# A weight ring of five raw buffers and four one-shot buffers, changed to a ring of nine

## Chip, cores and metric

The kernel runs on all 8 cores of one Trainium2 chip. The metric is the time of the slowest core in microseconds (us). Each core computes 64 of the 512 tokens (and two tokens of halo) and reads all the weights itself; the cores exchange nothing.

## What is computed

Two decoder layers in float32: layer 0 mixes tokens with latent attention, layer 1 with a gated short convolution. After each mixer comes a gated embedding. Cut to the stages that matter here:

```python
# layer 0
y = mla_mixer(rmsnorm(h), a_w_in, a_w_q_up, a_w_kv_up, ..., a_w_out)      # "ckv cq gate q kv", then "aout"
h = h + y
h = h + sigmoid(h @ ple_w_gate[0] + b) * rmsnorm(p[0] @ ple_w_proj[0])    # "ple0", "e0"
# layer 1
z = rmsnorm(h) @ b_w_in                                                  # 2048 x 8192, "conv"
b_gate, c_gate, hid, gate = split(z, 4)
y = (silu(gate) * b_gate * conv3(c_gate * hid)) @ b_w_out                # "bout"
h = h + y
h = h + sigmoid(h @ ple_w_gate[1] + b) * rmsnorm(p[1] @ ple_w_proj[1])    # "ple1", "e1"
```

## The kernel before

All weights pass in slots of up to 1 MB (128 x 2048 floats): the sync engine (SP) issues one DMA per slot into a raw buffer, ScalarE (L882) rounds the slot to `w_hi`, VectorE (L1170) writes the rest to `w_lo`, and TensorE multiplies with both. The split buffers `w_hi` and `w_lo` form a ring of three; the raw buffers form a ring of five. A load waits until the slot that held its buffer before has been split (`weights_split`). Slots `aout` 3 to 6 (`EARLY`) go to four more raw buffers, `early_a` and `early_b`, which lie over attention memory that is dead by then. Each of the four is loaded once, ahead of its use, and afterwards tensors of the later stages lie in that memory. All later slots use the ring of five. The stages after attention are `aout`, `ple0`, `conv`, `bout` and `ple1`, 16, 16, 64, 16 and 16 slots, with two slots of `e1` ahead of `bout`.

Of the kernel before, what the change touches and what calls it, by code (L numbers as in the profile page):

```python
# [19 lines left out]
F32 = mybir.dt.float32  # L20
F32R = mybir.dt.float32r
# [6 lines left out]
P = 128  # L28
D = 2048
T = 512  # L30
KT = D // P
TT = T // P
TAPS = 3
HALO = TAPS - 1
OWN = T // CORES
TOK = OWN + HALO
# [4 lines left out]
GROUP = 4  # L41
GROUPS = HEADS // GROUP
LORA = 512
LT = LORA // P
# [8 lines left out]
CHUNK = 512  # L53
CHUNKS = D // CHUNK
PER = CHUNK // P
SLOT = 2048
KPS = SLOT // CHUNK
SPC = KT // KPS
RAW = 5
RING = 3  # L60
KINDS = 4

EARLY_GAP = 4 * (2 * T + 2 * TT * TOK + 3 * HEADS * TOK + 2 * TT * GROUP * TOK + 2 * T + 2 * T + 2 * TT * TOK + CHUNK)
QCOLS = 2 * QKH

# [13 lines left out]
EARLY = {FIRST["aout"] + RAW - 2 + n: RAW + n for n in range(4)}  # L79
RAW_BUFFER, RAW_LOADS, RAW_BEFORE, _last = [], [], [], {}  # L80
for _s in range(SLOTS):
    _b = EARLY.get(_s, (_s - sum(e < _s for e in EARLY)) % RAW)
    RAW_BEFORE.append(_last.get(_b))
    RAW_BUFFER.append(_b)
    RAW_LOADS.append(RAW_BUFFER.count(_b))
    _last[_b] = _s
# [124 lines left out]
def build(nc, A, out):  # L211
    ctx = ExitStack()
    with ctx:
        def sb(name, shape, dt=F32, stack=ctx):
            return stack.enter_context(nc.sbuf_tensor(name, shape, dt))
# [4 lines left out]
        def overlay(name, *variants):  # L220

            made, most = {}, 0
            for variant in variants:
                size = 0
                with ExitStack() as stack:
                    for n, *kind in variant:
                        if n == "gap":
                            sb(f"{name}_gap{size}_{len(made)}", [P, kind[0] // 4], stack=stack)
                            size += kind[0]
                        else:  # L230
                            made[n] = sb(n, kind[0], kind[1], stack)
                            size += 4 * int(np.prod(kind[0][1:]))
                most = max(most, size)
            sb(name, [P, most // 4])
            return made
# [6 lines left out]
        B = overlay(  # L242
            "stage_region",
            [("x_hi", [P, KT, T], F32R), ("x_lo", [P, KT, T], F32R), ("x_raw", [P, X_RING, T], F32),
             ("angle", [P, 4, TT * HALF], F32), ("total", [P, T], F32), ("p_raw", [P, 2, PLE_KT, TOK], F32),
             ("mask", [P, T], F32)],
            [("c_hi", [P, TT, LORA], F32R), ("c_lo", [P, TT, LORA], F32R), ("cT_hi", [P, LT, T], F32R),
             ("cT_lo", [P, LT, T], F32R), ("kr_hi", [P, T], F32R), ("kr_lo", [P, T], F32R),
             ("cqT_hi", [P, LT, TOK], F32R), ("cqT_lo", [P, LT, TOK], F32R),
             ("qn_hi", [P, HEADS, TOK], F32R), ("qn_lo", [P, HEADS, TOK], F32R), ("q_both", [P, HEADS, TOK], F32R),  # L250
# [6 lines left out]
             ("r_lo", [P, 2 * TT, TOK], F32R), ("y_nat", [P, CHUNK], F32),  # L257
             ("kT_hi", [P, K_RING, T], F32R), ("kT_lo", [P, K_RING, T], F32R)],
            [("nat", [P, 2, CHUNK], F32), ("h1", [P, KT, TOK], F32), ("h1_hi", [P, KT, TOK], F32R),
             ("conv_out", [P, PER, OWN], F32), ("gate_T", [P, PER, OWN], F32), ("sigmoid", [P, PER, TOK], F32), ("gap", 736),  # L260
             ("u_both", [P, KT, 2 * OWN], F32R), ("yc_both", [P, KT, 2 * OWN], F32R),
             ("e_nat", [P, D], F32), ("h1_lo", [P, KT, TOK], F32R), ("eT", [P, KT, TOK], F32),
             ("h2", [P, KT, TOK], F32), ("u_hi", [P, KT, TOK], F32R), ("u_lo", [P, KT, TOK], F32R),
             ("h3", [P, KT, OWN], F32), ("work", [P, 4, PER, TOK], F32), ("gate_c", [P, CHUNK], F32),
             ("t_nat", [P, CHUNK], F32), ("out_sb", [P, 2, PER, OWN], F32), ("h2_sq", [P, KT, TOK], F32)],

            [("gap", 4 * 2 * TT * LORA), ("early_a", [P, 2, SLOT], F32), ("gap", EARLY_GAP), ("early_b", [P, 2, SLOT], F32)])
        N = overlay("c_region", [("c_nat", [P, TT, CKV], F32)],
                    [("oc_hi", [P, LT, GROUP * TOK], F32R), ("oc_lo", [P, LT, GROUP * TOK], F32R)])
        O = overlay("own_region", [("xo_hi", [P, KT, TOK], F32R), ("xo_lo", [P, KT, TOK], F32R)],  # L270
                    [("yT_hi", [P, KT, TOK], F32R), ("yT_lo", [P, KT, TOK], F32R)])
        x_own = sb("x_own", [P, KT, TOK])
        gates = sb("gates", [P, D])
        squares = sb("squares", [P, 2, T])
        cols = sb("cols", [P, NCOLS])
        p_hi, p_lo = sb("p_hi", [P, 2, PLE_KT, TOK], F32R), sb("p_lo", [P, 2, PLE_KT, TOK], F32R)
# [26 lines left out]
        xo_hi, xo_lo, yT_hi, yT_lo = O["xo_hi"], O["xo_lo"], O["yT_hi"], O["yT_lo"]  # L303
        c_nat, oc_hi, oc_lo = N["c_nat"], N["oc_hi"], N["oc_lo"]
# [3 lines left out]
        pT_hi, pT_lo, kT_hi, kT_lo = (B[n] for n in ("pT_hi", "pT_lo", "kT_hi", "kT_lo"))  # L308
        scores, r_wide, r_hi, r_lo = (B[n] for n in ("scores", "r_wide", "r_hi", "r_lo"))
        nat, h1, h1_hi, h1_lo, e_nat, eT = (B[n] for n in ("nat", "h1", "h1_hi", "h1_lo", "e_nat", "eT"))  # L310
        h2, u_hi, u_lo, u_both, yc_both = (B[n] for n in ("h2", "u_hi", "u_lo", "u_both", "yc_both"))

        h3, h3_both, sigmoid = B["h3"], u_both, B["sigmoid"]
        work, gate_c, t_nat = (B[n] for n in ("work", "gate_c", "t_nat"))
        conv_out, gate_T, out_sb, h2_sq = (B[n] for n in ("conv_out", "gate_T", "out_sb", "h2_sq"))

        banks = ctx.enter_context(nc.psum_tensor("banks", [P, 8, 512], F32))
        K_BANK, SUMS_BANK, S_BANK, U_BANK, IDLE_BANK, E_BANK = 4, 5, 6, 4, 4, 4
# [57 lines left out]
        def raw_slot(s):  # L376
            b, w = RAW_BUFFER[s], WIDTH[s]
            if b < RAW:
                return w_raw[:, b, 0:w]
            return (B["early_a"], B["early_b"])[(b - RAW) // 2][:, (b - RAW) % 2, 0:w]  # L380
# [35 lines left out]
        @block.sync  # L416
        def _(sp):
            for s in range(SLOTS):
                for c in X_BEFORE_SLOT.get(s, ()):
                    a, b = X_CHUNKS[c]  # L420
                    if b > X_RING:
                        sp.wait_ge(x_split, b - X_RING)
                        sp.wait_ge(x_squared, b - X_RING)
                        sp.wait_ge(own_copied, b - X_RING)
                    r = a % X_RING
                    sp.dma_start(x_raw[:, r:r + b - a, :], A["x"][a:b].rearrange("k p n -> p k n")).then_inc(
                        x_loaded[c], 16)
                if RAW_BEFORE[s] is not None:
                    sp.wait_ge(weights_split, RAW_BEFORE[s] + 1)
                if RAW_BUFFER[s] in (RAW, RAW + 1):  # L430

                    sp.wait_ge(weights_used, KV_SLOT["k", GROUPS - 1] + 1)
                if RAW_BUFFER[s] in (RAW + 2, RAW + 3):

                    sp.wait_ge(scores_done, HEADS)
                if s == SLOTS - 1:

                    for b in range(KPS):
                        w = slice(b * CHUNK, (b + 1) * CHUNK)
                        sp.dma_start(raw_slot(s)[:, w], A["w_" + STAGE_OF[s]][SOURCE[s]][:, w]).then_inc(last_loaded[b], 16)  # L440
                    continue
                src = A["w_" + STAGE_OF[s]][SOURCE.get(s, s - FIRST[STAGE_OF[s]])]
                sp.dma_start(raw_slot(s), src).then_inc(raw_loaded[RAW_BUFFER[s]], 16)
            for j in range(CHUNKS):
                sp.wait_ge(out_ready, j + 1)
                sp.dma_start(out[j], out_sb[:, j % 2].rearrange("p k n -> p (k n)")).then_inc(stored[j % 2], 16)
            for i in range(2):
                sp.wait_ge(stored[i], 16 * CHUNKS // 2)
# [1182 lines left out]
```

## Time and profile before

| | |
|---|---|
| time, median of 3 runs | 704.28 us (701.39 to 704.79) |
| span of the profiled execution, slowest core | 703.5 us |
| spans of the 8 cores | 694.6 to 703.5 us |
| TensorE busy | 622.5 us, 88% |
| VectorE busy | 528.1 us, 75% |
| ScalarE busy | 474.8 us, 67% |
| DMA | 184.50 MB, mean 262 GB/s |
| mean granted TensorE clock of the slowest core | 0.975 |

The profiled execution was timed by its own span, 703.5 us, which lies within the range of the timed runs. Busy shares are of the whole span. The DMA share is the mean over the core's 16 DMA engines; a stretch in which it stands at 1.00 moved data all the time.

### The profile page before, as it was taken

To read this page: it belongs to the slowest core of one execution; us is meant where nothing else is said; L and a number is where in the kernel's file an instruction comes from. 1 tells how busy PE (TensorE), PEld (TensorE's weight loads), DVE (VectorE), ACT (ScalarE), POOL (GpSimd) and SP (SyncE) were. 2 spreads that over 40 slices of the span, in tenths; PEclk is the share of its full clock that TensorE was granted. 3 is DMA by queue.
4 is the path that set the end of the run, shared out by engine and by line. 5 is a ranking of instruction groups with operands and counts; after the bars stand their busy time and mean duration, and the time that the engine had idled before them with its cause. 6 is when DMAs were issued, how large, how long until landed. Compare 5 with 4: busy or idle time off the path is not lost.

```text
span 703.5 us, 8614 instructions; the slowest of 8 cores (694.6 to 703.5 us)
## 1 busy us (share of the span) xinstructions
PE 622.5 (88%) x3364; PEld 454.9 (65%) x3364; DVE 528.1 (75%) x544; ACT 474.8 (67%) x523; POOL 89.9 (13%) x96
## 2 busy tenths in 40 slices
PE   6969999989999999999998987987977977777686
PEld 6969656667888888856654546655555545555464
DVE  2576889786555555699989989878778777879776
ACT  4546778784666555877677757767656677866674
POOL 2868110002010000010004410000000000100000
PEclk9989999997999999999999999999999999999998
DMA  8586599995011124649999999999999999999992
GB/s 243 164 247 240 208 284 337 334 313 185 14 61 61 61 82 171 247 159 291 322 349 340 337 322 325 345 337 345 332 323 337 347 339 340 327 332 338 342 337 74
DMA packets 29029, 184.50 MB, mean 262 GB/s; under 512 B 3195, under 2 KB 3963, under 8 KB 8637
## 3 DMA queue, kind: packets, MB, share of 16 engines
q1 hardware_dynamic: 28480, 183.51, 78.2%
q8 instruction: 27, 0.44, 0.3%
q10 hardware_dynamic: 509, 0.43, 0.2%
q14 instruction: 13, 0.11, 0.1%
HBM read 183.41 MB, written 0.52 MB: 261 GB/s over the span
## 4 chain that ended last, share of the span: by engine, by line
PE 36%; issue 29%; DMA 14%; DVE 13%; ACT 7%; POOL 1%; POOLq 0%; SPq 0%; ACTq 0%; DVEq 0%
PE banks L500 9%; PE banks L502 9%; PE banks L501 9%; DVE w_lo L1170 9%; DMA w_raw<-in_w_ple 8%; ACT w_hi L882 5%; PE banks L678 3%; DMA w_raw<-in_w_ckv 3%; DMA w_raw<-in_w_bout 2%; PE banks L649 2%; DMA w_raw<-in_w_conv 1%; PE banks L558 1%; PE banks L559 1%; PE banks L666 1%; PE banks L667 1%
## 5 line engine op out<-in xcount | busy, mean ns | idle before, releaser
L1170 DVE TENSOR_TENSOR w_lo<-w_raw,w_hi 128x2048 fp32r<-128x2048 f32 (+2 forms) x171 | 379.7, 2231 | 89.5 <-ACT w_hi L882 88.9
L882 ACT ACTIVATE w_hi<-w_raw 128x2048 fp32r<-128x2048 f32 (+2 forms) x171 | 317.6, 1860 | 121.1 <-DMA w_raw<-in_w_conv 53.2
L558 PE MATMUL banks<-w_hi,u_both 128*128 128x512 f32 x192 | 82.0, 427 | 37.0 <-DVE w_lo L1170 36.4
L559 PE MATMUL banks<-w_lo,u_both 128*128 128x512 f32 x192 | 78.1, 407 | 0.0
L558 PEld LDWEIGHTS banks<-w_hi,u_both 128*128 128x128 f32 x192 | 37.4, 195 | 57.4 <-DVE w_lo L1170 26.7
L500 PE MATMUL banks<-w_hi,u_hi 128*66 128x512 f32 x128 | 51.1, 399 | 3.4 <-DVE w_lo L1170 3.3
L502 PE MATMUL banks<-w_hi,u_lo 128*66 128x512 f32 x128 | 50.4, 393 | 0.0
L501 PE MATMUL banks<-w_lo,u_hi 128*66 128x512 f32 x128 | 50.3, 393 | 0.0
L500 PE MATMUL banks<-w_hi,x_hi 128*128 128x288 f32 x128 | 40.2, 314 | 8.6 <-DVE x_lo L1229 5.4
L559 PEld LDWEIGHTS banks<-w_lo,u_both 128*128 128x128 f32 x192 | 37.7, 196 | 6.8
L501 PE MATMUL banks<-w_lo,x_hi 128*128 128x288 f32 x128 | 39.6, 309 | 0.0
L502 PE MATMUL banks<-w_hi,x_lo 128*128 128x288 f32 x128 | 39.6, 309 | 0.0
L558 PE MATMUL banks<-w_hi,yc_both 128*128 128x512 f32 x64 | 26.5, 414 | 10.3 <-DVE w_lo L1170 8.1
L500 PE MATMUL banks<-w_hi,xo_hi 128*66 128x512 f32 x80 | 32.0, 399 | 1.9 <-DVE w_lo L1170 1.3
L477 POOL TENSOR_TENSOR r_e<-var_e,minus_half 66x1 f32<-66x1 f32 x2 | 5.1, 2531 | 218.3 <-DVE var_e L1451 218.3
L500 PEld LDWEIGHTS banks<-w_hi,x_hi 128*128 128x128 f32 x128 | 25.9, 203 | 9.2 <-DVE x_lo L1229 5.9
L501 PE MATMUL banks<-w_lo,xo_hi 128*66 128x512 f32 x80 | 31.5, 393 | 0.0
L502 PE MATMUL banks<-w_hi,xo_lo 128*66 128x512 f32 x80 | 31.4, 393 | 0.0
L500 PEld LDWEIGHTS banks<-w_hi,u_hi 128*66 128x66 f32 x128 | 17.4, 136 | 20.4 <-DVE w_lo L1170 6.1
L1229 DVE SCALAR_TENSOR_TENSOR x_lo<-x_raw,cols,x_hi 128x512 fp32r<-128x512 f32 x16 | 14.7, 929 | 20.4 <-ACT x_hi L896 20.4
L500 PE MATMUL banks<-cT_hi,w_hi 128*128 128x512 f32 x64 | 27.7, 433 | 1.6 <-DVE w_lo L1170 1.6
L500 PE MATMUL banks<-w_hi,h_hi 128*66 128x512 f32 x64 | 25.5, 398 | 3.4 <-DVE w_lo L1170 3.4
(267 smaller groups left out, 1300.9 us busy)
## 6 DMA issues: line engine op xcount, KB each, us to landing
w_raw<-in_w_conv SPq DMA_DIRECT2D x64, 1024.0 KB, 10.9
w_raw<-in_w_ple SPq DMA_DIRECT2D x31, 1024.0 KB, 10.8
w_raw<-in_w_gate SPq DMA_DIRECT2D x16, 1024.0 KB, 7.8
w_raw<-in_w_bout SPq DMA_DIRECT2D x16, 1024.0 KB, 10.9
w_raw<-in_w_aout SPq DMA_DIRECT2D x12, 1024.0 KB, 6.3
w_raw<-in_w_kv SPq DMA_DIRECT2D x7, 1024.0 KB, 9.3
w_raw<-in_w_q SPq DMA_DIRECT2D x8, 768.0 KB, 6.9
w_raw<-in_w_ckv SPq DMA_DIRECT2D x8, 576.0 KB, 10.7
```

Source lines behind the costliest of these rows:

```text
L500: pe.matmul(dst, sh, mh, start=start, stop=False)
L501: pe.matmul(dst, sh, ml, start=False, stop=False)
L502: return pe.matmul(dst, sl, mh, start=False, stop=stop)
L558: pe.matmul(dst, still[0][:, k, :], mh, start=k == 0, stop=False)
L559: mm = pe.matmul(dst, still[0][:, k, :], ml, start=False, stop=k == KT - 1)
L649: mm = pe.matmul(banks[:, SUMS_BANK, m:m + 1], squares[:, i, t * P:(t + 1) * P], ones[:, 0:1], start=True, stop=True)
L666: pe.matmul(dst, r_hi[:, i * TT + t, :], ident_r[:], start=True, stop=False)
L667: mm = pe.matmul(dst, r_lo[:, i * TT + t, :], ident_r[:], start=False, stop=True)
L678: mm = pe.matmul(dst, still, moving, start=m == 0, stop=m == len(products) - 1)
L882: act.activation(w_hi[:, s % RING, 0:WIDTH[s]], raw_slot(s), ACT.Copy).then_inc(weights_hi, 1)
L1170: dve.tensor_tensor(w_lo[:, s % RING, 0:WIDTH[s]], raw_slot(s), f32(w_hi[:, s % RING, 0:WIDTH[s]]), ALU.subtract).then_inc(weights_split, 1)
L1229: dve.scalar_tensor_tensor(x_lo[:, k, :], x_raw[:, k % X_RING, :], col("norm0", k), f32(x_hi[:, k, :]), ALU.mult, ALU.subtract).then_inc(x ...
```

## The change

The buffer of a slot is now chosen differently: `aout` 3 to 6 still go first to the four extra buffers, under the same waits, but every later slot goes to the buffer whose last use is the oldest, out of all nine. A reload still waits only for the split of the slot that the buffer held. So from slot `aout` 12 on, a slot's load waits for the split of the slot nine before it. The tensors that lay over the four buffers in the later stages move to other memory that is dead then: `u_hi` and `u_lo` to the latents' region, `h2_sq`, `t_nat` and `out_sb` to the region of the attention output, `h3` over `x_own`, `yc_both` over `gates`. No instruction computes anything else than before.

```diff
--- before.py
+++ after.py
@@ -60,6 +60,7 @@
 RING = 3
 KINDS = 4
 
+EARLY_A, EARLY_BYTES = 4 * 2 * TT * LORA, 4 * 2 * SLOT
 EARLY_GAP = 4 * (2 * T + 2 * TT * TOK + 3 * HEADS * TOK + 2 * TT * GROUP * TOK + 2 * T + 2 * T + 2 * TT * TOK + CHUNK)
 QCOLS = 2 * QKH
 
@@ -79,7 +80,12 @@
 EARLY = {FIRST["aout"] + RAW - 2 + n: RAW + n for n in range(4)}
 RAW_BUFFER, RAW_LOADS, RAW_BEFORE, _last = [], [], [], {}
 for _s in range(SLOTS):
-    _b = EARLY.get(_s, (_s - sum(e < _s for e in EARLY)) % RAW)
+    if _s in EARLY:
+        _b = EARLY[_s]
+    elif _s < RAW:
+        _b = _s
+    else:
+        _b = min(_last, key=_last.get)
     RAW_BEFORE.append(_last.get(_b))
     RAW_BUFFER.append(_b)
     RAW_LOADS.append(RAW_BUFFER.count(_b))
@@ -257,20 +263,21 @@
              ("r_lo", [P, 2 * TT, TOK], F32R), ("y_nat", [P, CHUNK], F32),
              ("kT_hi", [P, K_RING, T], F32R), ("kT_lo", [P, K_RING, T], F32R)],
             [("nat", [P, 2, CHUNK], F32), ("h1", [P, KT, TOK], F32), ("h1_hi", [P, KT, TOK], F32R),
-             ("conv_out", [P, PER, OWN], F32), ("gate_T", [P, PER, OWN], F32), ("sigmoid", [P, PER, TOK], F32), ("gap", 736),
-             ("u_both", [P, KT, 2 * OWN], F32R), ("yc_both", [P, KT, 2 * OWN], F32R),
+             ("conv_out", [P, PER, OWN], F32), ("gate_T", [P, PER, OWN], F32), ("sigmoid", [P, PER, TOK], F32),
+             ("gap", EARLY_A - 15648 + EARLY_BYTES),
              ("e_nat", [P, D], F32), ("h1_lo", [P, KT, TOK], F32R), ("eT", [P, KT, TOK], F32),
-             ("h2", [P, KT, TOK], F32), ("u_hi", [P, KT, TOK], F32R), ("u_lo", [P, KT, TOK], F32R),
-             ("h3", [P, KT, OWN], F32), ("work", [P, 4, PER, TOK], F32), ("gate_c", [P, CHUNK], F32),
-             ("t_nat", [P, CHUNK], F32), ("out_sb", [P, 2, PER, OWN], F32), ("h2_sq", [P, KT, TOK], F32)],
-
-            [("gap", 4 * 2 * TT * LORA), ("early_a", [P, 2, SLOT], F32), ("gap", EARLY_GAP), ("early_b", [P, 2, SLOT], F32)])
+             ("h2", [P, KT, TOK], F32), ("u_both", [P, KT, 2 * OWN], F32R), ("work", [P, 4, PER, TOK], F32),
+             ("gate_c", [P, CHUNK], F32)],
+
+            [("gap", EARLY_A), ("early_a", [P, 2, SLOT], F32), ("gap", EARLY_GAP), ("early_b", [P, 2, SLOT], F32)])
         N = overlay("c_region", [("c_nat", [P, TT, CKV], F32)],
-                    [("oc_hi", [P, LT, GROUP * TOK], F32R), ("oc_lo", [P, LT, GROUP * TOK], F32R)])
+                    [("oc_hi", [P, LT, GROUP * TOK], F32R), ("oc_lo", [P, LT, GROUP * TOK], F32R)],
+                    [("u_hi", [P, KT, TOK], F32R), ("u_lo", [P, KT, TOK], F32R)])
         O = overlay("own_region", [("xo_hi", [P, KT, TOK], F32R), ("xo_lo", [P, KT, TOK], F32R)],
-                    [("yT_hi", [P, KT, TOK], F32R), ("yT_lo", [P, KT, TOK], F32R)])
-        x_own = sb("x_own", [P, KT, TOK])
-        gates = sb("gates", [P, D])
+                    [("yT_hi", [P, KT, TOK], F32R), ("yT_lo", [P, KT, TOK], F32R)],
+                    [("h2_sq", [P, KT, TOK], F32), ("t_nat", [P, CHUNK], F32), ("out_sb", [P, 2, PER, OWN], F32)])
+        X = overlay("x_own_region", [("x_own", [P, KT, TOK], F32)], [("h3", [P, KT, OWN], F32)])
+        G = overlay("gates_region", [("gates", [P, D], F32)], [("yc_both", [P, KT, 2 * OWN], F32R)])
         squares = sb("squares", [P, 2, T])
         cols = sb("cols", [P, NCOLS])
         p_hi, p_lo = sb("p_hi", [P, 2, PLE_KT, TOK], F32R), sb("p_lo", [P, 2, PLE_KT, TOK], F32R)
@@ -308,11 +315,12 @@
         pT_hi, pT_lo, kT_hi, kT_lo = (B[n] for n in ("pT_hi", "pT_lo", "kT_hi", "kT_lo"))
         scores, r_wide, r_hi, r_lo = (B[n] for n in ("scores", "r_wide", "r_hi", "r_lo"))
         nat, h1, h1_hi, h1_lo, e_nat, eT = (B[n] for n in ("nat", "h1", "h1_hi", "h1_lo", "e_nat", "eT"))
-        h2, u_hi, u_lo, u_both, yc_both = (B[n] for n in ("h2", "u_hi", "u_lo", "u_both", "yc_both"))
-
-        h3, h3_both, sigmoid = B["h3"], u_both, B["sigmoid"]
-        work, gate_c, t_nat = (B[n] for n in ("work", "gate_c", "t_nat"))
-        conv_out, gate_T, out_sb, h2_sq = (B[n] for n in ("conv_out", "gate_T", "out_sb", "h2_sq"))
+        h2, u_both, u_hi, u_lo = B["h2"], B["u_both"], N["u_hi"], N["u_lo"]
+        x_own, h3, gates, yc_both = X["x_own"], X["h3"], G["gates"], G["yc_both"]
+
+        h3_both, sigmoid = u_both, B["sigmoid"]
+        work, gate_c, conv_out, gate_T = (B[n] for n in ("work", "gate_c", "conv_out", "gate_T"))
+        t_nat, out_sb, h2_sq = O["t_nat"], O["out_sb"], O["h2_sq"]
 
         banks = ctx.enter_context(nc.psum_tensor("banks", [P, 8, 512], F32))
         K_BANK, SUMS_BANK, S_BANK, U_BANK, IDLE_BANK, E_BANK = 4, 5, 6, 4, 4, 4
@@ -427,10 +435,10 @@
                         x_loaded[c], 16)
                 if RAW_BEFORE[s] is not None:
                     sp.wait_ge(weights_split, RAW_BEFORE[s] + 1)
-                if RAW_BUFFER[s] in (RAW, RAW + 1):
+                if s in EARLY and RAW_BUFFER[s] in (RAW, RAW + 1):
 
                     sp.wait_ge(weights_used, KV_SLOT["k", GROUPS - 1] + 1)
-                if RAW_BUFFER[s] in (RAW + 2, RAW + 3):
+                if s in EARLY and RAW_BUFFER[s] in (RAW + 2, RAW + 3):
 
                     sp.wait_ge(scores_done, HEADS)
                 if s == SLOTS - 1:
```

## Rows read from the trace of the kernel before

**Rows 1.** Stretches (us) of the slowest core: busy us (instructions), clock, DMA share, GB/s.

```profile
300.00:305.00 5.00, 5.00 (x23) 2.97 (x22) 4.93 (x5) 3.71 (x3) 2.20 (x1) 1.00 1.03 295
305.00:310.00 5.00, 4.80 (x27) 3.02 (x26) 4.59 (x3) 4.69 (x4) 0.00 (x0) 1.00 0.43 182
310.00:315.00 5.00, 5.00 (x24) 2.90 (x23) 4.65 (x5) 3.03 (x3) 0.00 (x0) 1.00 0.00 0
315.00:320.00 5.00, 5.00 (x25) 3.00 (x24) 3.57 (x3) 3.80 (x3) 0.00 (x0) 1.00 0.53 172
320.00:325.00 5.00, 5.00 (x29) 3.11 (x28) 4.50 (x3) 4.32 (x3) 0.00 (x0) 1.00 0.91 303
```

**Rows 2.** The same view from 345 us to the last weight's arrival (columns PE, PEld, DVE, ACT, POOL).

```profile
345.00:685.00 340.00, 284.23 (x1243) 187.21 (x1240) 280.33 (x208) 237.89 (x181) 21.20 (x10) 0.98 1.00 336
```

**Rows 3.** Waits of ScalarE from 345 to 685 us: total us, times, longest.

```profile
ACT w_hi L882 <- DMA w_raw<-in_w_conv: 53.2, 52, 1.8
ACT w_hi L882 <- DMA w_raw<-in_w_ple: 18.3, 17, 2.6
```

## Prediction of the change's effect

> Where the change acts first, DMA is not the limit: while the early slots are split, at about 300 to 315 us, nothing frees a ring buffer, and the transfers run dry. From 305 to 325 us the DMA shares are 0.43, 0.00, 0.53 and 0.91, so the queues stand idle for 2.85 + 5.00 + 2.35 + 0.45 = 10.65 us, while TensorE is busy all the time [rows 1]. From 345 us to the last weight the order is reversed: the DMA share is 1.00 at 336 GB/s, while TensorE is busy 284 and VectorE 280 of 340 us [rows 2], and the split on ScalarE waits for weights again and again, 53.2 + 18.3 us in two groups alone [rows 3]. So the end is set by the bytes still to be moved once the queues never rest again.
>
> The change removes that rest. The splits of the four early slots now release four buffers, and four megabytes are requested some 13 us sooner. No byte and no split is added. Data moved in the old gap would flow at the rate of its neighbours, about 300 GB/s [rows 1], so 10.65 us of gap carry 3.2 MB, which at 336 GB/s [rows 2] are 9.5 us less of the saturated stretch. The compute engines can take this up: they have over 55 us to spare in the 340 us [rows 2], so the backlog is gone long before the end. Beyond the gap a deeper ring gives nothing, because the share is 1.00 already.
>
> 704.3 - 9.5 gives 694.8 us. The strongest way to the other side: with nine transfers queued and all eight cores loading through the former gap, the cores share a memory limit, the rate falls by about 3% over 340 us, and the gain is eaten up, for about 705 us. On the good side, a deeper queue might lift 336 GB/s by 1%, which gives 691 us. I expect 694.8 us, 690.5 to 699.5 us, with chances of 0.88 for faster by over 0.5%, 0.09 for within 0.5% and 0.03 for slower.

## The result, and the profile after

The changed kernel takes 693.10 us (median of 4 runs, 691.98 to 693.69) against 702.84 us for the kernel before beside it (4 runs, 700.66 to 704.79). The ratio is 0.9862, with a 95% interval of 0.9831 to 0.9894: 9.7 us less, between 7.5 and 11.9 us. In some executions of these kernels cores of one die run slower at a lower granted clock; every time, median and ratio below leaves those executions out.

Head and total lines of the page of the changed kernel (the profiled core here is core 4, before it was core 5):

```profile
span 690.9 us, 8614 instructions; the slowest of 8 cores (681.4 to 690.9 us)
PE 630.3 (91%) x3364; PEld 463.9 (67%) x3364; DVE 527.5 (76%) x544; ACT 473.0 (68%) x523; POOL 88.0 (13%) x96
DMA packets 29029, 184.50 MB, mean 267 GB/s; under 512 B 3195, under 2 KB 3963, under 8 KB 8637
```

Instructions, packets and bytes are those of before, and VectorE and ScalarE are busy as long as before (527.5 and 473.0 us). The same work is done in less time.

The stretches of the changed kernel, slowest core, that answer to [rows 1] and [rows 2] (columns: PE, PEld, DVE, ACT and POOL busy, granted clock, DMA share, GB/s):

```profile
300.00:305.00 5.00, 4.75 (x22) 2.61 (x20) 4.93 (x6) 3.38 (x2) 2.54 (x1) 1.00 0.73 247
305.00:310.00 5.00, 4.79 (x25) 2.89 (x24) 4.97 (x4) 4.90 (x3) 0.00 (x0) 1.00 1.03 372
310.00:315.00 5.00, 5.00 (x26) 3.05 (x25) 4.60 (x4) 3.61 (x4) 0.00 (x0) 1.00 0.93 280
315.00:320.00 5.00, 5.00 (x22) 2.97 (x21) 4.20 (x4) 3.13 (x2) 0.00 (x0) 0.91 0.96 293
320.00:325.00 5.00, 5.00 (x24) 3.06 (x23) 3.61 (x2) 4.12 (x4) 0.00 (x0) 0.81 1.00 318
345.00:675.00 330.00, 293.97 (x1263) 197.75 (x1261) 285.44 (x213) 241.73 (x186) 19.24 (x10) 0.94 1.00 338
```

From 305 to 325 us the DMA shares were 0.43, 0.00, 0.53 and 0.91; now they are 1.03, 0.93, 0.96 and 1.00. The idle stretch is gone but for short rests (the share is 0.73 from 300 to 305 us). Over all eight cores, the idle time from 300 to 370 us fell from 11.3 to 1.9 us on average. The saturated part behind it runs at 338 GB/s on this core (before 336) and ends some 10 us earlier; TensorE is busy 294 of 330 us in it, where it was busy 284 of 340.

What ScalarE waited for between 345 and 675 us in the changed kernel (total us, times, longest), to be set beside [rows 3]:

```profile
ACT w_hi L890 <- PE banks L510: 33.7, 32, 2.6
ACT w_hi L890 <- PE banks L567: 19.5, 14, 3.3
ACT w_hi L890 <- DMA w_raw<-in_w_ple: 7.1, 6, 1.7
ACT w_hi L890 <- DMA w_raw<-in_w_bout: 4.8, 5, 1.3
```

The wait for `conv` weights, 53.2 us before, is not in the list any more. ScalarE now waits for TensorE to free the split buffers (`w_hi`), because weights lie ready in the raw buffers. How long that lasts is told by the time from a load's issue to its landing. Loads of the kernel before, issued from 400 to 440 us (KB each, median us to landing):

```profile
w_raw<-in_w_conv SPq DMA_DIRECT2D x13, 1024.0 KB, 9.9
```

Loads of the changed kernel issued from 400 to 440 us:

```profile
w_raw<-in_w_conv SPq DMA_DIRECT2D x8, 1024.0 KB, 9.4
```

And from 600 to 640 us:

```profile
w_raw<-in_w_ple SPq DMA_DIRECT2D x5, 1024.0 KB, 23.5
```

At 336 GB/s a load of 1024 KB occupies the DMA engines for about 3.1 us. A landing time of 9.4 us means that about three loads are under way and the other six buffers hold data; at 23.5 us, seven or eight of the nine are under way. So the stock of loaded weights is drawn down slowly, and on this core it is used up only at about 600 us. On cores 0 to 3, whose granted clock was higher in this execution (0.97 against 0.94), loads issued from 480 to 520 us already took 19.4 to 21.0 us, where cores 4 to 7 had 11.2 to 15.2 us: there the stock was nearly used up at about 520 us.

### The profile page after: what moved, and what is told of

It is laid out like the page before. It is cut to its first block, busy times and chain, and to the rows that moved or that the text cites. A ratio compares the mean times of both kernels' runs of the same rounds, so it can differ in the third digit from the quotient of the medians.

```text
span 690.9 us, 8614 instructions; the slowest of 8 cores (681.4 to 690.9 us)
## 1 busy us (share of the span) xinstructions
PE 630.3 (91%) x3364; PEld 463.9 (67%) x3364; DVE 527.5 (76%) x544; ACT 473.0 (68%) x523; POOL 88.0 (13%) x96
## 4 chain that ended last, share of the span: by engine, by line
PE 56%; DVE 17%; DMA 15%; ACT 8%; issue 3%; POOL 1%; SPq 0%; ACTq 0%; DVEq 0%; POOLq 0%
PE banks L508 15%; PE banks L510 14%; PE banks L509 14%; DVE w_lo L1178 11%; DMA w_raw<-in_w_ple 7%; ACT w_hi L890 6%; DMA w_raw<-in_w_bout 6%; PE banks L686 3%; DMA w_raw<-in_w_ckv 3%; PE banks L566 2%; PE banks L657 2%; PE banks L567 2%; PE banks L828 1%; PE banks L674 1%; PE banks L675 1%
## 5 line engine op out<-in xcount | busy, mean ns | idle before, releaser
L1178 DVE TENSOR_TENSOR w_lo<-w_raw,w_hi 128x2048 fp32r<-128x2048 f32 (+2 forms) x119 | 261.0, 2205 | 60.1 <-ACT w_hi L890 59.1
L890 ACT ACTIVATE w_hi<-w_raw 128x2048 fp32r<-128x2048 f32 (+2 forms) x119 | 217.7, 1834 | 63.5 <-PE banks L510 32.6
L1178 DVE TENSOR_TENSOR w_lo<-early_b,w_hi 128x2048 fp32r<-128x2048 f32 x28 | 63.7, 2288 | 10.6 <-ACT w_hi L890 10.6
L1178 DVE TENSOR_TENSOR w_lo<-early_a,w_hi 128x2048 fp32r<-128x2048 f32 x28 | 63.7, 2288 | 6.5 <-ACT w_hi L890 6.3
L890 ACT ACTIVATE w_hi<-early_a 128x2048 fp32r<-128x2048 f32 x28 | 53.4, 1914 | 21.8 <-PE banks L510 13.4
L890 ACT ACTIVATE w_hi<-early_b 128x2048 fp32r<-128x2048 f32 x28 | 53.4, 1911 | 17.5 <-PE banks L510 9.8
L508 PE MATMUL banks<-w_hi,u_hi 128*66 128x512 f32 x128 | 52.7, 412 | 1.3 <-DVE w_lo L1178 1.3
L509 PE MATMUL banks<-w_lo,u_hi 128*66 128x512 f32 x128 | 52.6, 411 | 0.0
L510 PE MATMUL banks<-w_hi,u_lo 128*66 128x512 f32 x128 | 52.5, 410 | 0.0
L1237 DVE SCALAR_TENSOR_TENSOR x_lo<-x_raw,cols,x_hi 128x512 fp32r<-128x512 f32 x16 | 14.6, 922 | 20.8 <-ACT x_hi L904 20.8
## 6 DMA issues: line engine op xcount, KB each, us to landing
early_b<-in_w_conv SPq DMA_DIRECT2D x15, 1024.0 KB, 11.2
```

Of the source, the lines that this page charges most:

```text
L508: pe.matmul(dst, sh, mh, start=start, stop=False)
L509: pe.matmul(dst, sh, ml, start=False, stop=False)
L510: return pe.matmul(dst, sl, mh, start=False, stop=stop)
L890: act.activation(w_hi[:, s % RING, 0:WIDTH[s]], raw_slot(s), ACT.Copy).then_inc(weights_hi, 1)
L1178: dve.tensor_tensor(w_lo[:, s % RING, 0:WIDTH[s]], raw_slot(s), f32(w_hi[:, s % RING, 0:WIDTH[s]]), ALU.subtract).then_inc(weights_split, 1)
L1237: dve.scalar_tensor_tensor(x_lo[:, k, :], x_raw[:, k % X_RING, :], col("norm0", k), f32(x_hi[:, k, :]), ALU.mult, ALU.subtract).then_inc(x ...
```

## The experiments

The time was explained by one theory, that the gain is the idle stretch filled, and it has two rivals: that nine buffers make the saturated 340 us faster by themselves, and that the new places of the tensors do something. Four kernels were run on another chip, beside the kernel before, which took 705.49 us there (median of 18 runs). The expected times were written down for the first chip, where the kernel before takes 702.84 us, so they are compared below by what each saves.

### The tensors moved, the ring as before

```diff
-    if _s in EARLY:
-        _b = EARLY[_s]
-    elif _s < RAW:
-        _b = _s
-    else:
-        _b = min(_last, key=_last.get)
+    _b = EARLY.get(_s, (_s - sum(e < _s for e in EARLY)) % RAW)
```

> The tensors lie where the changed kernel has them, but the buffers are chosen as before: five in the ring, the four early ones loaded once. Theory (the gain is the idle stretch of the DMA engines after the early slots, filled): the stretch is back, about 10.6 us of it between 303 and 325 us, and the time is that of the kernel before, 702.8 us within 1.5 us. Rival (the new places of the tensors make VectorE or ScalarE faster or spare a wait): about 693 us, or some part of the way.

Two executions took 703.90 and 706.29 us; the kernel before took 704.10 to 707.76 us. Two executions are too few for an interval. The stretches of its slowest core:

```profile
305.00:310.00 5.00, 5.00 (x25) 3.02 (x25) 4.57 (x4) 4.52 (x4) 0.00 (x0) 1.00 0.39 138
310.00:315.00 5.00, 5.00 (x23) 3.00 (x22) 4.68 (x3) 3.25 (x2) 0.00 (x0) 1.00 0.00 0
315.00:320.00 5.00, 5.00 (x27) 3.01 (x26) 3.57 (x3) 3.76 (x5) 0.00 (x0) 1.00 0.45 165
320.00:325.00 5.00, 5.00 (x26) 3.10 (x25) 4.50 (x4) 3.56 (x2) 0.00 (x0) 1.00 0.99 318
```

The idle stretch is there and the time is the old one, as the theory had it. This run alone bounds the effect of the new places only roughly; the next one does it better.

### The ring of nine, with the idle stretch put back

```diff
+                if s == FIRST["aout"] + 12:
+                    sp.wait_ge(weights_split, FIRST["aout"] + 8)
```

> The changed kernel with its ring of nine to the end, and one wait more: the load of aout slot 12 also waits until aout slot 7 has been split, as in the kernel before; the three loads behind it may then follow at once. Theory (filled gap): the DMA share falls to 0 for some 10 us again between 303 and 318 us, is 1.00 behind it, and the time is 701 to 703 us, the gain gone. Rival (nine buffers instead of five make the 340 saturated us faster, by a higher rate or fewer short waits): the gap costs nothing or little, and the time stays near 693 to 695 us.

The median is 705.75 us (9 runs), the ratio 0.9994 (0.9976 to 1.0012): 0.4 us less than before, between 0.8 us more and 1.7 us less. All of the gain is gone; the rival had 8 to 10 us less. Its stretches, slowest core:

```profile
305.00:310.00 5.00, 5.00 (x25) 3.11 (x26) 4.57 (x3) 4.64 (x4) 0.00 (x0) 1.00 0.33 138
310.00:315.00 5.00, 5.00 (x24) 2.92 (x23) 4.68 (x4) 3.12 (x2) 0.00 (x0) 1.00 0.00 0
315.00:320.00 5.00, 5.00 (x26) 3.10 (x25) 3.57 (x3) 3.76 (x5) 0.00 (x0) 1.00 0.47 165
320.00:325.00 5.00, 5.00 (x27) 3.02 (x26) 4.50 (x4) 3.68 (x2) 0.00 (x0) 1.00 0.96 288
345.00:685.00 340.00, 284.59 (x1232) 186.68 (x1230) 279.57 (x204) 234.70 (x178) 19.22 (x10) 0.98 1.00 334
```

The loads of this kernel issued from 400 to 440 us show that the deep ring was in use:

```profile
w_raw<-in_w_conv SPq DMA_DIRECT2D x9, 1024.0 KB, 23.7
early_a<-in_w_conv SPq DMA_DIRECT2D x2, 1024.0 KB, 23.9
```

Seven or eight loads were under way in this stretch, where the kernel before has three or four (its landings take 9.9 us), and the rate from 345 to 685 us was 334 GB/s against 336 (slowest core each). More loads under way move no more bytes. Both rivals fall with this run: it has nine buffers to the end and the tensors in their new places, and differs from the changed kernel only by the one wait, which brings the stretch of idle DMA back.

### Nine buffers for a few loads only

```diff
-        _b = min(_last, key=_last.get)
+        _b = min((b for b in _last if b < RAW or _s < FIRST["ple0"] + 0), key=_last.get)
```

> The changed kernel with nine buffers only up to aout slot 15; from ple0 on a load takes the oldest of the five ring buffers. So the four extra buffers serve exactly four loads more than before, those of aout 12 to 15. Theory (filled gap): the old gap is filled; issuing pauses for four splits, some 12 us from about 316 us, while the four loads in flight last about 10 us, so a new gap of 2 to 3 us opens at about 326 us: 695 to 697 us. Rival (depth in the saturated part): nearly all of it runs with five buffers, so the time goes back to 701 to 703 us.

Measured were 703.16 us (9 runs) and a ratio of 0.9964 (0.9947 to 0.9981): 2.5 us less than before, between 1.3 and 3.7 us. The theory had 6 to 8 us less, and the rival hardly any gain, at most 2 us. The stretches of its slowest core say why:

```profile
315.00:330.00 15.00, 15.00 (x75) 9.19 (x74) 13.03 (x10) 10.93 (x8) 0.00 (x0) 1.00 1.01 335
330.00:335.00 5.00, 5.00 (x27) 3.04 (x26) 4.66 (x6) 3.54 (x4) 0.00 (x0) 1.00 0.96 342
335.00:340.00 5.00, 5.00 (x26) 3.08 (x25) 4.55 (x4) 3.32 (x2) 0.00 (x0) 1.00 0.21 85
340.00:345.00 5.00, 5.00 (x26) 3.06 (x25) 4.79 (x5) 3.90 (x3) 0.00 (x0) 1.00 0.46 151
345.00:350.00 5.00, 5.00 (x26) 3.04 (x25) 4.55 (x3) 3.52 (x3) 0.00 (x0) 1.00 0.95 290
```

The idle stretch was not removed, only put off by some 25 us and shortened: 0.20 + 3.95 + 2.70 + 0.25 = 7.1 us here against 10.65 (from 300 to 370 us and over all eight cores, 8.8 against 11.3). The expected 2 to 3 us were wrong on two counts. The chosen buffers kept the distance of nine up to `ple0` 4, and then the distance fell to five at once, so that the waits of two neighbouring loads lie five splits apart and not four: the core issued nothing from 326.9 to 341.5 us, 14.6 us. And the first load after the pause, issued alone, took 4.9 us from issue to landing, where each load adds 3.1 us in a full queue.

### Five buffers for the last 32 loads

```diff
-        _b = min(_last, key=_last.get)
+        _b = min((b for b in _last if b < RAW or _s < FIRST["bout"] + 0), key=_last.get)
```

> The changed kernel with nine buffers up to the last conv and e1 slots, five from bout on, so for the last 32 loads. Theory (filled gap): at that point the compute engines have caught up, loads take 18 to 20 us to land, so more than five of the nine buffers wait for data and the queue doesn't run dry: DMA share 1.00 and 693 us, at most 694.5. Rival (depth gives rate or spares short waits wherever DMA is saturated): the last 100 us run as before and a third of the gain is lost, 696 us.

694.79 us, ratio 0.9852 (0.9828 to 0.9877), which is the full gain (the changed kernel has 0.9862): 10.4 us less than before, between 8.7 and 12.1 us. The rival had 6.8 us less, which lies outside. The slowest core from 600 to 675 us:

```profile
600.00:675.00 75.00, 58.99 (x258) 44.21 (x257) 61.27 (x45) 51.28 (x36) 0.00 (x0) 0.95 1.00 335
```

And its loads issued from 600 to 640 us:

```profile
w_raw<-in_w_bout SPq DMA_DIRECT2D x7, 1024.0 KB, 11.3
```

Landings take 11.3 us instead of 23.5, and the DMA share stays 1.00. (On one of the eight cores it fell to 0.43 for 5 us at the change to five buffers, at about 590 us.) On this chip, where the granted clock of the cores was 0.97 to 0.99, the stock was used up earlier: loads issued from 480 to 520 us took 23.1 us on the slowest core, and those from 520 to 560 us 24.2 us, where 18 to 20 us were expected before the cut. Where the compute engines wait for data anyway, a ring of five keeps the DMA engines as full as one of nine.

### The five kernels together

The idle time of the DMA engines from 300 to 370 us, added up from stretches of 5 us as 5 us times (1 - share), a share over 1 taken as 1, mean of the 8 cores of the profiled execution; and the time saved, worked out from the ratios. The kernel before and the changed kernel were profiled on the first chip, the others on the second:

| kernel | idle us | less than before | time saved, us (95%) |
|---|---|---|---|
| before | 11.3 | | |
| nine buffers, idle stretch put back | 11.6 | -0.3 | 0.4 (-0.8 to 1.7) |
| nine buffers up to `ple0` 4 | 8.8 | 2.5 | 2.5 (1.3 to 3.7) |
| the change | 1.9 | 9.4 | 9.7 (7.5 to 11.9) |
| nine buffers up to `bout` | 1.3 | 10.0 | 10.4 (8.7 to 12.1) |

The kernel with the tensors moved and the old ring has 11.4 us of idle time. The time saved is the idle time removed, about one to one within the intervals.

## Why the prediction was right

The main cause of the outcome: the change fills a stretch of about 10 us in which the DMA engines had nothing to do, ahead of 340 us in which they are the limit. With that stretch put back by one wait (the load of `aout` 12 also waits until `aout` 7 is split), and nothing else changed, the kernel took its old time, although it kept nine buffers and all moved tensors: 705.75 us against 705.49 us for the kernel before beside it, on a second chip (ratio 0.9994, 0.9976 to 1.0012). Without the stretch the ratio is 0.9862 on the first chip, and on the second 0.9852 for a kernel that keeps nine buffers up to `bout`.

- **What bounds the kernel.** The prediction said that while the four early slots are split, no ring buffer is freed, so the transfers run dry, although TensorE is busy all the time; and that from 345 us on the bytes still to be moved set the end. Both hold. Between 305 and 325 us the DMA share was 0.43, 0.00, 0.53 and 0.91, and in the changed kernel it is 0.93 or more in each of these four stretches. The Trainium skill, page "Perfetto Trace Analysis", section "Optimization Strategy", says that the most contended engine can change between regimes of one kernel, and that the gaps of that engine are to be sought within the regime of interest. The trace agrees on the first, with TensorE busy for 5.00 of 5.00 us at a DMA share of 0.00 from 310 to 315 us and DMA at 1.00 with TensorE 84% busy from 345 us on. On the second it shows more: the gap that counted here lay on the DMA engines, but ahead of the regime in which they are the limit.

- **The sum.** The prediction took 10.65 us of idle time, let them carry 3.2 MB at 300 GB/s, priced those at 336 GB/s as 9.5 us, and came to 694.8 us. Measured were 9.7 us less and 693.1 us. The bytes bear the term out: from 300 to 325 us the eight cores moved at 191 GB/s before and at 312 GB/s after, on average, which is 3.0 MB more. Two small terms were not in the sum. From 325 to 345 us the mean rate rose from 314 to 344 GB/s, which is 0.6 MB, and the loads ahead ran a little later, by 0.4 MB at 300 us. At 370 us the changed kernel is about 3.5 MB ahead, worth about 10 us at 337 GB/s. The times alone can't tell 9.5 from 10.65 us, as the interval is 7.5 to 11.9 us, so that the forecast of 9.5 us lies within 0.2 us of the measured median is in part luck.

- **How much sooner the loads start.** The prediction gave some 13 us. On core 5, the load of `aout` 12 was issued at 315.98 us before and at 306.47 us after, with the loads ahead of it 0.9 us later than before: 10.4 us sooner, four splits of 2.6 us each. This number was too large, but it was not a term of the sum, which rests on the idle time.

- **No further gain from depth.** The prediction held that a deeper ring gives nothing where the share is 1.00 already. With nine buffers and the idle stretch put back, loads took 23.7 us to land instead of 9.9, so more than twice as many were under way, and the rate was 334 GB/s, against 336 before. With five buffers for the last 32 loads the full gain stayed, at 694.79 us. The upside that was named was 1% more rate from a deeper queue. The profiled execution of the changed kernel did run 1% faster from 370 to 600 us, 339 GB/s against 336 before as means of the eight cores, worth about 2 us of that execution. But the depth is not the reason: the kernel with the idle stretch put back had its queue deeper in that stretch and ran at 335 GB/s, and the kernel cut to five buffers only at `bout`, the same up to about 580 us, ran at 336 GB/s. Both ran on the other chip, where the kernel with five buffers and the moved tensors ran at 335 GB/s. What raised the rate in that one execution stays open.

- **The danger that was named.** The eight cores might have met a shared memory limit and lost 3% of their rate. They did not lose any: 338 GB/s after, 336 before, on the slowest core. The Trainium skill, page "HBM Reference", section "Specifications (TRN2)", gives a share of about 358 GB/s for a core when both cores of a memory domain stream; the 336 to 338 GB/s of this kernel, before and after, lie 6% under it. That this share is the limit here was not tested.

- **The backlog.** The prediction said that the compute engines, with over 55 us to spare, would work off the stock of loaded weights "long before the end". They did, but late. The time from issue to landing tells how many of the nine buffers wait for data, at about 3.1 us for each. In the changed kernel it was 9.4 us between 400 and 440 us and 23.5 us between 600 and 640 us on the slowest core, so there the stock was used up only at about 600 of 691 us. On the four cores with the higher granted clock (0.97 against 0.94) it was nearly used up at about 520 us. Until then the four extra buffers are needed to store it. With the extra buffers taken away behind the fifth load of `ple0`, at about 330 us, the loads paused for five splits, the DMA engines stood idle for 7.1 us on the slowest core, and only 2.5 us of the gain were left (ratio 0.9964). Taken away from `bout` on, after the stock was used, they cost nothing that the times show (ratio 0.9852). So the prediction passed over a condition of the gain: the loads brought forward must have somewhere to lie until the compute engines have gained on the DMA engines.

## What to carry to other kernels

In a kernel that ends in a long stretch bound by transfers, look at the stretch before it for any time in which the DMA share is low, and count it in us. In this kernel that was the gain of requesting sooner, about one to one, because the compute engines had over 55 us to spare afterwards. Then give the loads brought forward a place until the compute engines have caught up: cutting the ring before that gave most of the gain back, and after it the extra buffers did nothing. Judge a ring's depth by the landing time of its loads: at three times a load's own time (here 9.9 us against 3.1) the engines were full, and more depth moved no more bytes.

## What the runs showed of the hardware

- Once three or four loads of 1024 KB were under way, more of them did not raise the rate: 9.9 us and 23.7 us to landing went with 336 and 334 GB/s.
- The granted clock of one die fell without a cost in time. In all four runs of the changed kernel the four cores of the second die had a mean granted clock of 0.93 to 0.95, the first die 0.96 to 0.98, where 1.00 is the level of 2.4 GHz. On the profiled core it stood at 0.91 from 315 to 320 us and at 0.81 from 320 to 325 us, with TensorE busy for 5.00 of 5.00 us in each stretch since 310 us; the kernel before was as busy there at a clock of 1.00, so the busy time does not explain it, and the reason stays open. The medians of the two dies were 686.7 and 687.3 us. On the other chip the kernel with five buffers from `bout` on, whose slowest core had 0.97, saved as much (ratio 0.9852 against 0.9862). TensorE doesn't set the end here, so its clock doesn't either. The lower clock went with a stock of loaded weights that lasted longer: loads issued from 480 to 520 us took 11.2 to 15.2 us to land on the second die and 19.4 to 21.0 us on the first.
